# Three down units of expert 0 loaded before the ranking of the experts, two of them split before its activation

**Trace summary.** How to read it: one execution, slowest core, us unless ns; L and a number is a source line. 1 busy time by engine, 2 the same in 40 slices (tenths; PEclk the granted TensorE clock), 3 DMA queues, 4 the chain that set the end, 5 groups by cost and what they waited for, 6 DMA issues and landing times.

```text
span 1894.3 us, 27253 instructions
## 1 busy us (share of the span) xinstructions
PE 1844.8 (97%) x8660; PEld 1308.1 (69%) x8660; DVE 1126.2 (59%) x1366; ACT 943.4 (50%) x1310; POOL 336.1 (18%) x401
## 2 busy tenths in 40 slices
PE   7999999999999999998999999999999999999998
PEld 5888888888888888886555655565556655665563
DVE  6768768768768333356754655466546654655456
ACT  4766676676677222334543554355435543455341
POOL 0322322321320000013111121122202120212010
PEclk9999999999999999998999999999999999999999
DMA  5231232222231322457999999999999999999998
GB/s 188 68 103 58 89 102 78 69 103 77 69 125 45 101 90 98 143 192 284 369 421 422 422 421 422 421 422 421 421 422 421 422 421 422 421 421 421 422 420 347
DMA packets 88431, 511.61 MB, mean 270 GB/s; under 512 B 12837, under 2 KB 15949, under 8 KB 38089
## 3 DMA queue, kind: packets, MB, share of 16 engines
q1 hardware_dynamic: 80872, 492.69, 64.7%
q0 software_dynamic: 6944, 16.36, 2.3%
q10 hardware_dynamic: 576, 2.10, 0.3%
HBM read 503.13 MB, written 25.44 MB: 279 GB/s over the span
## 4 chain that ended last, share of the span: by engine, by line
PE 78%; DMA 12%; DVE 5%; issue 3%; ACT 2%; SPq 0%; POOL 0%; DVEq 0%; ACTq 0%; POOLq 0%
PE bank L1825 19%; PE bank L1242 15%; PE bank L1630 10%; DMA big<-in_w 9%; PE bank L1270 7%; PE bank L1845 7%; PE bank L1854 6%; PE bank L1837 2%; DVE w_lo L2385 2%; PE bank L1321 1%; PE bank L1304 1%; PE bank L1775 1%; PE bank L1391 1%; DVE x_lo L2397 1%; ACT w_hi L2090 1%
## 5 line engine op out<-in xcount | busy, mean ns | idle before, releaser
L2385 DVE TENSOR_TENSOR w_lo<-big,w_hi 128x2048 fp32r<-128x2048 f32 x141 | 321.9, 2291 | 209.0 <-ACT w_hi L2090 208.1
L2090 ACT ACTIVATE w_hi<-big 128x2048 fp32r<-128x2048 f32 x141 | 268.9, 1918 | 230.9 <-DMA big<-in_w 212.8
L1845 PE MATMUL bank<-big,keep 128*64 128x512 f32 x896 | 203.1, 598 | 0.0
L1242 PE MATMUL bank<-h_hi,wm_hi 128*128 128x512 f32 x416 | 171.1, 411 | 0.0
L2385 DVE TENSOR_TENSOR w_lo<-keep,w_hi 128x2048 fp32r<-128x2048 f32 x48 | 109.9, 2292 | 102.5 <-ACT w_hi L2090 102.4
L1242 PE MATMUL bank<-h_hi,wm_lo 128*128 128x512 f32 x416 | 162.9, 392 | 0.0
L1242 PE MATMUL bank<-h_lo,wm_hi 128*128 128x512 f32 x416 | 162.1, 390 | 0.0
L1825 PE MATMUL bank<-w_hi,x_hi 128*128 128x512 f32 x512 | 143.9, 403 | 4.0 <-DVE w_lo L2385 4.0
L2090 ACT ACTIVATE w_hi<-keep 128x2048 fp32r<-128x2048 f32 x48 | 92.2, 1921 | 105.4 <-DMA keep<-in_w 95.5
L1845 PEld LDWEIGHTS bank<-big,keep 128*64 128x64 f32 x896 | 60.0, 136 | 117.8 <-issue 117.8
L1825 PE MATMUL bank<-w_lo,x_hi 128*128 128x512 f32 x512 | 137.5, 390 | 0.0
(11 more groups left out here) (364 smaller groups left out, 3579.7 us busy)
## 6 DMA issues: line engine op xcount, KB each, us to landing
big<-in_w SPq DMA_DIRECT2D x290, 1024.0 KB, 12.3
keep<-in_w SPq DMA_DIRECT2D x94, 1024.0 KB
big<-in_w_mix SPq DMA_DIRECT2D x72, 512.0 KB, 3.3
keep<-in_w_tail SPq DMA_DIRECT2D x44, 512.0 KB, 3.2
keep<-in_x SPq DMA_DIRECT2D x8, 512.0 KB, 4.8
keep<-y_tok SPq DMA_DIRECT2D x4, 1024.0 KB
big<-y_tok SPq DMA_DIRECT2D x4, 1024.0 KB
big<-in_w_tail SPq DMA_DIRECT2D x4, 512.0 KB, 3.7
```

The source lines that it names most:

```text
L1242: ins = pe.matmul(to[:], w[:, k], h[:, k], start=(k == 0 and w is hi and h is h_hi), stop=(k == KT - 1 and w is lo))
L1845: ins = pe.matmul(bank[2 * (c // 2)][r, :], x_s[:, n % 4, CS * (n // 4):CS * (n // 4 + 1)], raw[s][:, c * 512:(c + 1) * 512], start=False, ...
L2090: act.activation(w_hi[:, s], raw[r], ACT.Copy).then_inc(hi_ready, 1)
L2385: dve.tensor_tensor(w_lo[:, s], raw[r], w_hi[:, s].bitcast(F32), ALU.subtract).then_inc(lo_ready, 1)
```

**Timings so far.**

| | us |
|---|---|
| median of three timed runs | 1898.16 |
| the three runs | 1897.67, 1898.16, 1899.43 |
| span of the profiled execution | 1894.3 |
| start of expert 0's first unit on PE | 878.3 |
| busy PE / DVE / ACT / POOL | 1844.8 / 1126.2 / 943.4 / 336.1 |

**Computes.**

```python
logits = einsum('td,de->te', hf, w_router) + b_router
top_val, top_idx = lax.top_k(logits, TOP_K)          # 4 of 32
top_w = softmax(top_val)
...
gu = xb @ w1[e] + b1[e]                              # 1024 -> 2048
gate, up = gu[:, :1024], gu[:, 1024:]
act = (up + 1.0) * (gate * sigmoid(1.702 * gate))    # both clamped at 7
yb = act @ w2[e] + b2[e]                             # 1024 -> 1024
```

**Modification.**

`KNOWN` names the down units (2,0), (2,1) and (2,2). Since expert 0 has the first place anyway, SP issues their loads right behind unit 7 of expert 0, ahead of its wait for the ranking, into `raw[0]`, `raw[1]` and `raw[2]`. `FIRST_LOADS` is the order of loads of the first step: the three known units, then the other nine as `STEP` has them. The order of use by PE stays `STEP`. `place_of` and `freed` follow the new order for this one step. ACT splits (2,0) and (2,1) ahead of expert 0's activation, DVE splits (2,0) ahead of it; `last_places()` moves from behind the split of (2,0) to behind that of (2,1), which is now the first split of that step on DVE. PE's first pair is written out ahead of its loop, since its buffers differ from those of the later pairs.

```diff
+KNOWN = ((2, 0), (2, 1), (2, 2))
+FIRST_LOADS = KNOWN + tuple(u for u in STEP if u not in KNOWN)
+SPLIT_EARLY = 2
...
                     return LAST_ORDER.index((kind, p))
+                if isinstance(j, int) and j == 0 and kind == "S":
+                    return FIRST_LOADS.index(STEP[p])
...
                 sp.wait_ge(res_ready, NT + 1)
                 sp.dma_start(raw[7], w1[0, 7]).then_inc(raw_in[7], 16)
+                for m, n in KNOWN:
+                    s = slot_of(0, "S", STEP.index((m, n)))
+                    sp.dma_start(raw[s], down_source(slice(0, 1), n)).then_inc(raw_in[s], 16)
...
+                    if before[0] == "S" and isinstance(n, int) and n == 0:
+                        before = ("S", STEP.index(FIRST_LOADS[before[1]]))
...
-                    for p, (m, n) in enumerate(STEP):
+                    first = isinstance(j, int) and j == 0 and kind == "S"
+                    for m, n in FIRST_LOADS[len(KNOWN):] if first else STEP:
+                        p = STEP.index((m, n))
                         freed(j, kind, p)
...
-                pairs(pe, body, False, False)
+                pairs(pe, body, True, False)
...
+                for n in range(SPLIT_EARLY):
+                    split(0, "S", STEP.index((2, n)))
                 silu_b(0)
...
-                        if p == FIRST2 and isinstance(j, int) and j == 0:
+                        if STEP[p] == (2, 1) and isinstance(j, int) and j == 0:
                             last_places()
...
+                split(0, "S", FIRST2)
                 swiglu_b(0)
```

More of the change, by code:

```diff
@@ L1509, in _, with down_source @@
                 sp.dma_start(raw[7], w1[0, 7]).then_inc(raw_in[7], 16)
+                def down_source(e, n):
+                    return w2[e, 2 * n:2 * n + 2].rearrange("a k p n -> (a k p) n").rearrange("(p k) n -> p (k n)", k=2)
+                for m, n in KNOWN:
+                    s = slot_of(0, "S", STEP.index((m, n)))
+                    sp.dma_start(raw[s], down_source(slice(0, 1), n)).then_inc(raw_in[s], 16)
                 def expert(b):
@@ L1519, in load @@
                     else:
-                        src = w2[bass.ds(e, 1), 2 * n:2 * n + 2].rearrange("a k p n -> (a k p) n").rearrange(
-                            "(p k) n -> p (k n)", k=2)
+                        src = down_source(bass.ds(e, 1), n)
                         dst = raw[s]
@@ L2147, in step_s @@
                     for p in range(FIRST2, 12):
-                        if STEP[p][0] == 2:
+                        if STEP[p][0] == 2 and not (isinstance(j, int) and j == 0 and STEP[p][1] < SPLIT_EARLY):
                             split(j, "S", p)
@@ L2460, in step_s @@
                     for p in range(FIRST2, 12):
-                        if STEP[p][0] == 2:
+                        if STEP[p][0] == 2 and not (isinstance(j, int) and j == 0 and p == FIRST2):
                             split(j, "S", p)
```

**Outcome.**

| | before | after |
|---|---|---|
| median of the timed runs (four each) | 1897.95 | 1908.81 |
| lowest and highest | 1897.67, 1899.43 | 1907.35, 1909.54 |
| span of the profiled execution | 1894.3 | 1906.4 |

The forecast was 1904.4 us with a range of 1901.0 to 1908.5: slower, as forecast, but by 10.9 us where the sum had 6.2, and the median lies 0.3 us above the range's upper end.

What follows compares the result with a forecast made beforehand. The prediction took the gapless load stream after 908 us as the bound. Load 10's start moves +6.2 us, gather and PE's first pair count 0, so 1898.2 + 6.2 = 1904.4 us, range 1901.0 to 1908.5.

Steps and rivals of the forecast that it cites:

- What bounds the kernel: Expert stage: the load stream, without a gap after 908 us, sets the end, which moves as load 10's start moves.
- Part 1, three loads moved ahead: Behind unit 7's load: they fill the idle stretch from 866.90 us, 7.5 us of work; gather cost taken as 0, +3.6 at worst.
- Part 2, loads 3 to 7: Expert 0's loads still wait for splits at PE's pace, staying at 886.75 to 897.60 us; the change buys nothing there.
- Part 3, loads 8 to 10: They wait for DVE's splits of down units; load 10 flows from 919.4 in place of 913.2 us, +6.2.
- the hold: Load 10 waits for the split of (2,2), behind last_places() on DVE; the splits of (2,1) and (2,2) start 9.7 us apart.
- The late table load: On ACT, behind two early copies, it delays the activation 0.5 us, of which about 0.2 comes through to `a_lo`.
- PE's first pair written out: Code form of PE's first pair: taken as 0, with 0.3 us to either side.
- The signs: Right: DMA share near zero 912.5 to 919, gather landed by 876.5. Wrong: PE's first unit after 879.5, later gaps.
- B: Rival: stream restarts behind last_places() and the gather is late, PE up to 3.6 us later; 1908.0 us at worst; 12%.
- A: The forecast itself: the stream restarts behind last_places(); 1904.4 us, 1902.9 to 1906.4; 72%.
- C: Rival: no change, DVE reaching (2,2) earlier or last_places() costing SP less, up to 5.0 us of delay within 0.2%; 10%.
- D: Rival: faster, the three loads' gain in the empty stretch is kept; 1890.7 us; 6%.

Runs made afterwards that it cites:

- e1: Changed kernel with last_places() moved behind the split of (2,2); 1905.16 us, ratio 1.0033.
- e4: Changed kernel with last_places() moved behind the split of (2,2) and the three known loads issued behind the gather; 1902.85 us, ratio 1.0023.
- e7: Kernel before with three extra 1 MB loads issued behind unit 7's load, their data unused; 1901.52 us, ratio 1.0014.
- e10: e9 with unit 7's load of expert 0 issued behind the last store, not ahead of it; 1900.87 us, ratio 1.0006.
- e6: e4 with only one split ahead of the activation on ACT, (2,1) being copied behind it; 1899.6 us, ratio 1.0007.
- e11: Changed kernel with its order of loads, splits and last_places() taken back, PE's first pair still written out; 1899.61 us, ratio 1.0003.
- e5: Kernel before with one added wait: SP holds load 10 until DVE is through last_places(); 1903.51 us, ratio 1.0027.
- e9: e8 with its early load issued behind the gather, not behind the wait for the ranking; 1900.62 us, ratio 1.0006.
- e8: Changed kernel with only (2,0) known, loaded behind the wait for the ranking, and one early split on ACT; 1903.03 us, ratio 1.0027.
- e2: Changed kernel with SP awaiting the stores of all four tiles of rows before the three known loads; 1910.2 us, ratio 1.0061.
- e3: Changed kernel with SP awaiting the gather of expert 0's rows before the three known loads; 1906.79 us, ratio 1.0042.

**Why the prediction came out as it did.**

**What bounds the kernel: held, but half of it was missing.** The end moves with the start of load 10, one to one: +9.1 us there, +9.3 at pair 14. "For any k from which on the stream has no gap" is right for a stream that is later. It was not seen that PE's own limit lies at the same place within 0.1 us, though the earlier trace rows has both numbers; e1 and e4 were expected too low for that reason.

**Part 1, three loads moved ahead: the step that failed.** The prediction said "I take 0" for the gather, with 3.6 us at worst, and gave the store no term at all, since it "already ran beside unit 7's load". The gather did keep its time. The store did not: 8.69 us in place of 6.18, +2.5, and e7, which has this cause alone, costs 2.8 us in medians. The known loads flowed until about 876 us (the share is 1.01 in 871 to 874, 0.25 in 876 to 878), so they were there when the store was issued at 865.75. The DMA view of after, by queue (packets, MB, share of the 16 engines), splits the 8.69 us. SP's loads are q1, the store is q10. In the window from 865.75 to 869.00 there is no row of q10 at all:

```profile
q1 hardware_dynamic: 169, 1.25, 99.7%
```

From 870 to 874 both queues move:

```profile
q1 hardware_dynamic: 158, 1.14, 68.1%
q10 hardware_dynamic: 139, 0.51, 31.0%
```

So the store first stood for over 3 us behind loads that were under way, and then moved about as many packets as they did, but smaller ones, and had under a third of the engines' time. In e10, with no load beside it, all of the store's 144 packets moved between 867.4 and 869.0, under 2.5 us after its issue at 866.68. The Trainium skill, "DMA: Bandwidth & Descriptors", section Queues, rings and completion order, has each DMA engine take turns between the queues that have work; the trace agrees from 870 us on, with 158 packets of the loads to 139 of the store; why none of the store's moved before 869, it does not show. The mistake was to weigh the other traffic for the gather and not for the store, which is as much on the chain.

**Part 2, loads 3 to 7: held.** They are issued from 891.02 (before 886.75) at intervals of 2.7 us, PE's pace, 4.3 us later, as unit 0 is.

**Part 3, loads 8 to 10: the hold held, the activation was mis-sized.** 9.72 us between the splits where 9.74 were forecast; SP released by `w_lo`; nothing empty behind load 10. The late table load was forecast at 0.5 us on ACT (it was 0.57: PE was done at 905.47, the activation began at 906.07, where before 0.03 us lay between the two) with 0.2 coming through; 0.73 came through. ACT ends its part later, PE turns the activation at 907.79 and not at 903.24, its idle time grows to 1.88 us, and the granted clock is 0.57 in 908 to 912. e6 against e4 shows that this belongs to the second early split.

```profile
908.00:912.00 4.00, 4.00 (x16) 2.32 (x17) 2.57 (x4) 3.00 (x3) 0.38 (x1) 0.57 0.44 154
```

**PE's first pair written out, "I take 0, with 0.3 us to either side": too little.** The profiles give 1.0 us at the end of the program, from the last stores. In the medians it lies within e11's interval, so that it rests on the traces alone.

**The signs.** The empty stretch, the release by `w_lo`, the DMA links ahead of 1000 us and the stream without a gap behind load 10 came as named, if some microseconds later. Two others did not: the gather landed at 880.7 and not by 876.5, and PE's first unit began at 882.7, which the prediction itself named as a sign of being wrong (later than 879.5). Less the drift of 1.8 us they are 878.9 and 880.9, still outside.

**The rivals.** Of the four, what came true is B, "the same and a late gather", which had 12%, and not A, which had 72%: the mechanism of A, which e5 prices at 4.8 us by itself, and on top of it a late start of the gather by the store's last packets, which B names. The median lies above A's bounds (up to 1906.4) and 0.8 us above B's worst, 1908.0, since the activation and the end of the program added what neither counted. Two slips in the working change nothing: A's upper bound comes to 1906.9 by its own terms, and C's 5.0 us to 4.8. C and D did not occur. For D, e9 and e6 show that it was out of reach: even with the early loads free of cost, no later gap and no hold, the time stays that of the kernel before, because PE's limit is there too.

The rule in the same page of the Trainium skill, section Rules for kernel authors, is to issue a DMA early and wait late. No run here gained by it: e6 and e9 issue one or three loads ahead of their place at no cost, and end at 1.0007 and 1.0006.

**The median.** 6.2 of the forecast, 2.6 from the store and the gather, 0.5 from the activation, 1.0 at the end: 10.3 us, against 10.9 between the medians. The remaining 0.6 lies well within the interval of the ratio (7.4 to 12.9 us).

**What to carry to other kernels.**

Ahead of moving a load forward, look at what lies beside it on the DMA engines, not only at whether the engines have idle time over the stretch: a store that the chain waits for pays at once. Then write down which instruction frees the buffer that the load fills, since an in-order queue behind a late release holds every later load. And where two limits of a stage meet, compute both before counting a gain: one that is moved earlier gives its lead back within a few buffers.

**What the runs showed of the hardware.**

- **One store, three prices.** The same 512 KB store took 2.6 us with nothing beside it (e10), 6.2 beside the end of one load of 1 MB (before; 4.7 to 6.1 in other profiles), and 8.7 beside four (after, e7, 8.8 in e1).
- **The indirect gather** took 5.2 to 5.4 us whenever no load, or only the start of one, flowed beside its data, also where the early loads ended just ahead of it, and 7.6 (e8) and 8.1 (e2) where one did.
- **The clock at the activation.** In after, e2, e3 and e4 PE is idle there for 1.88 or 1.89 us, and the granted clock then falls to 0.5 (1.2 GHz) for 3 to 3.5 us. In e1 the same 1.88 us is followed by no fall, the clock stays at 1.00 (2.4 GHz). With 1.54 us of idle time (the nine other profiles) it never fell. Why e1 is spared is open.
- **The last stores.** In all ten profiles of kernels built from the changed kernel the last stores of 256 KB land in 3.4 to 3.9 us (the median of the last two; in e6 of the last one alone), in all four of kernels built from the one before in 2.5. e11 shows that the form of the code suffices for it; which part of it, and by what path, was not tried and stays open. In the trace of after the last issue on SP also takes 0.82 us where it took 0.33 before; e4, where it takes 0.33, has the late landing all the same, so that is not the cause.

```profile
1902.33 0.82 SPq L1630 DMA_DIRECT2D out_rows<-keep  x1
```

```profile
1891.38 0.33 SPq L1614 DMA_DIRECT2D out_rows<-keep  x1
```
